# Eight experts with whole fp32 products of 96 tokens in four column blocks, a ring of 17, and expert 0 always first

## What was changed

Places stay eight, even ones wide, odd ones narrow, but a wide place now holds 96 tokens (HOLD) and takes plain fp32 as well: three thirds of 32 tokens, each third over four blocks of 32 array columns, with 256 columns of a piece moving into each block (`side_by_side`). `up`, `turn` and `down` are shared by both widths. Pieces of w1 and w3 are laid out anew: a piece holds two blocks of the contraction for 1024 columns, 512 of w1 and 512 of w3, interleaved by 128. All splits of the experts' pieces, of `hsel` and of `actT` go, and with them their buffers; the room makes the experts' ring 17 slots, two of them over the mixers' buffer of rounded pieces.

silu and the product with it run on two stretches for a wide place (`sides`), and a wide result is copied to `yexp` in twelve pieces of 32 x 256, six by VectorE and six by ScalarE (`yexp_more`).

Expert 0 gets a key of a million, so it always stands in place 0. Its 42 loads have fixed addresses and go ahead of the wait for `placed`: four as the slots of `ring_a` come free in the output projection, the others after `out1b` is drained. The second pass keeps own columns (`overs`, OVER_PLACE), run on VectorE after the first choice.

The diff, cut to its core:

```diff
-RING, RING_EXPERT, RING_OVER = 5, 10, 7
-HIGH_MIX, HIGH_DENSE, HIGH_EXPERT, HIGH_OVER = 2, 4, 4, 3
+RING, RING_EXPERT, RING_OVER = 5, 17, 14
+HIGH_MIX, HIGH_DENSE = 2, 4
...
-PLACE_HOLDS = [P if wide else P // 2 for wide in WIDE]
+HOLD = 96
+THIRDS = HOLD // 32
+PLACE_HOLDS = [HOLD if wide else P // 2 for wide in WIDE]
+PLACE_MOST = [min(T, 2 * T // max(r, 1)) for r in PLACE_RANK]
+OVER_PLACE = list(range(EXPERTS)) + [p for p in range(EXPERTS) if PLACE_MOST[p] > PLACE_HOLDS[p] + HOLD]
...
-    put("key", -np.arange(8.0)[None, :])
+    put("key", np.where(np.arange(8) == 0, 1e6, -np.arange(8.0))[None, :])
...
+        for n in range(FIRST_EXPERT, FIRST_EXPERT + RING - 1):
+            load(n, n - RING)
         drained(sp, 1, "out1b")
+        for n in range(FIRST_EXPERT + RING - 1, FIRST_EXPERT + EXP_PIECES):
+            load(n, n - RING_EXPERT if n >= FIRST_EXPERT + RING_EXPERT else None)
         sp.wait_ge(sem("placed"), 1)
-        for i in range(EXPERTS):
+        for i in range(1, EXPERTS):
...
-        def wide_up(tag, first, k, g, e):
...
-                    a, last = parts(pb[b][:, :], (hsel_h[:, c, :], hsel_l[:, c, :]),
-                                    wparts(n0 + c // 4, c % 4, 512, slice(0, 512)), c == 0, c == KC - 1)
...
+        def side_by_side(bank0, lhsT, rhs, wide, first, last):
+            if wide:
+                for r in range(THIRDS):
+                    for q in range(4):
+                        ins = smm(pb[bank0 + r // 2][32 * q:32 * q + 32, 256 * (r % 2):256 * (r % 2) + 256],
+                                  lhsT[:, 32 * r:32 * r + 32], rhs[:, 256 * q:256 * q + 256], first and r % 2 == 0, last and r != 0)
+            else:
+                for half in range(2):
+                    ins = smm(pb[bank0][64 * half:64 * half + 64, :], lhsT[:, 0:64], rhs[:, 512 * half:512 * half + 512], first, last)
+            return ins
+
+        def up(tag, first, wide, k, g, e):
+            if g >= 2:
+                pe.wait_ge(sem(tag + "act"), k * EXP_GROUPS + (g - 1))
+            for c in range(KC):
+                n = first + 4 * g + c // 2
+                if c % 2 == 0:
+                    arrived(n, e)
+                ins = side_by_side(2 * (g % 2), hsel[:, c, :], raw(n).rearrange("p (k n) -> p k n", k=2)[:, c % 2, :],
+                                   wide, c == 0, c == KC - 1)
...
-            for j in range(4):
+            for j in range(THIRDS if wide else 2):
                 ins = nc.tensor.transpose(pb[6][:, j * P:j * P + P], act[:, g % 2, j * P:j * P + P], ident)
...
+                for i in range(2):
+                    b = 2 * c + i
+                    at = b if wide else 4 * (b // 4) + 2 * (b % 2) + b % 4 // 2
+                    ins = side_by_side(4, actT[:, at, :], raw(n).rearrange("p (k n) -> p k n", k=2)[:, i, :],
+                                       wide, b == 0, b == EXP_BLOCKS - 1)
...
+        def yexp_more(tag, s):
+            act_e.wait_ge(sem(tag + "down"), s + 1)
+            for r in range(THIRDS):
+                for q in range(2, 4):
+                    ins = a(yexp[32 * r:32 * r + 32, 256 * q:256 * q + 256],
+                            pb[4 + r // 2][32 * q:32 * q + 32, 256 * (r % 2):256 * (r % 2) + 256], ACT.Copy)
+            ins.then_inc(sem(tag + "yexp_more"), 1)
...
         places()
         choose_place(0)
+        overs()
```

More of the change, by code:

```diff
@@ L284, in build @@
     ring_a, ring_a_r = both("ring_a", [P, RING, PIECE])
+    placed_high = placed[0]
     high_a = place("high_a", [P, HIGH_MIX, PIECE], F32R)
@@ L432, in build @@
     top[0] = experts_at
[L433 to L436, removed]
+    sil, act = (area(2, 128 * THIRDS) for _ in range(2))
+    pick = area(TT, HOLD)
     pickg = area(TT, P)
@@ L1142, in gather @@
         def gather(tag, wide):
-            width = P if wide else P // 2
+            width = HOLD if wide else P // 2
             for b in range(2):
@@ L1196, in wide_down @@
             for c in range(EXP_BLOCKS // 2):
                 n = first + 4 * EXP_GROUPS + c
-                pe.wait_ge(sem("split_lo"), SPLIT_NO[n] if e is None else e * EXP_PIECES + SPLIT_NO[n])
+                arrived(n, e)
                 if c % 2 == 0:
[L1200 to L1242, removed]
[L1243 to L1249 removed]
+                    pe.wait_ge(sem(tag + "actT"), k * EXP_GROUPS + (c // 2 + 1))
@@ L1279, in expert @@
             for g in range(2, EXP_GROUPS):
-                up(g)
-                turn(g - 1)
+                up(tag, first, wide, k, g, e)
+                turn(tag, wide, k, g - 1)
             if after is not None:
@@ L1285, in expert @@
                 gather(tag, after)
-            turn(EXP_GROUPS - 1)
+            turn(tag, wide, k, EXP_GROUPS - 1)
             if s is not None:
                 pe.wait_ge(sem(tag + "added"), s * 4 + 4)
-            if wide:
-                wide_down(tag, first, o, e)
-            else:
-                narrow_down(tag, first, o)
+            down(tag, first, wide, k, e)
         route()
@@ L2247, in expert @@
                 if g == 4:
                     following()
-                if g < EXP_GROUPS:
-                    lo(4 * g + 2)
-                    if s is not None and g == 2:
-                        add(tag, s, 1)
-                    lo(4 * g + 3)
-            if wide:
-                actT_low(tag, o, EXP_GROUPS - 1)
-            for j in range(4 * EXP_GROUPS + 2, EXP_PIECES):
-                lo(j)
         def choose_place(i):
             if i < EXPERTS:
-                at = slice(i, i + 1)
-                choose("main_", WIDE[i], column(of_place, at), column(of_place, at, 2), column(of_place, at, 4))
+                choose("main_", WIDE[i], slice(i, i + 1))
@@ L2356, in lay_out @@
         for g in range(EXP_GROUPS):
-            for w in (f["moe_w1"][0, e], f["moe_w3"][0, e]):
-                n = columns(n, w[:, 512 * g:512 * g + 512])
+            for side, w in enumerate((f["moe_w1"][0, e], f["moe_w3"][0, e])):
+                v = w[:, 512 * g:512 * g + 512].reshape(4, 2, P, 4, P).transpose(0, 2, 1, 3, 4)
+                pieces[n:n + 4].reshape(4, P, 2, 4, 2, P)[:, :, :, :, side, :] = v
+            n += 4
         n = rows(n, f["moe_w2"][0, e])
```

301 lines of the change are left out of this document (128 added, 173 removed).

## The computation

```python
def swiglu(t, w1, w3, w2):
    return (jax.nn.silu(t @ w1) * (t @ w3)) @ w2

def moe_swiglu(h, router, w1, w3, w2):
    t = h.reshape(b * s, d)                                # 256 x 1024
    top_v, top_i = lax.top_k((t @ router), 2)              # 2 of 8 experts a token
    gate = sum(one_hot(top_i, 8) * softmax(top_v))
    for e in range(8):                                     # w1, w3: 1024 x 3584; w2: 3584 x 1024
        y = y + gate[:, e:e + 1] * swiglu(t, w1[e], w3[e], w2[e])
```

## Baseline

| | us |
|---|---|
| median of 3 runs | 1806.81 (1806.36 to 1812.59) |
| the profiled execution | 1807.4 |
| its span, first to last instruction | 1805.6 |
| TensorE busy | 1686.7 (93%) |
| VectorE busy | 1010.3 (56%) |
| ScalarE busy | 758.5 (42%) |
| transfers | 472.29 MB, mean 262 GB/s |

### Profiler output for the unedited kernel

One profiled execution on the slowest core, in us unless ns is written; L12 is line 12 of the kernel. 1 busy time (PEld: TensorE's weight loads), 2 busy tenths in 40 slices (PEclk: granted clock), 3 DMA queues, 4 the chain that ended last, 5 costly groups with the idle time before them and its releaser, 6 DMA issues.

```text
span 1805.6 us, 24280 instructions
## 1 busy us (share of the span) xinstructions
PE 1686.7 (93%) x9958; PEld 1308.1 (72%) x9958; DVE 1010.3 (56%) x1180; ACT 758.5 (42%) x829; POOL 28.2 (2%) x17
## 2 busy tenths in 40 slices
PE   6999989899998999999789998899979999799996
PEld 6977777699987977686678863688637876378761
DVE  4657773645635756774579710896118861188601
ACT  4544513544524544513367500675016640267310
POOL 0000020000000000110000000000000000000000
PEclk9989999999999989999889999999999999999998
DMA  6423302354653423303099999998999899998996
GB/s 263 164 85 129 137 24 94 137 192 179 240 190 138 157 93 123 117 26 115 12 398 414 355 415 427 426 379 344 425 427 421 343 382 424 426 415 339 385 426 274
DMA packets 65264, 472.29 MB, mean 262 GB/s; under 512 B 7232, under 2 KB 7232, under 8 KB 8320
## 3 DMA queue, kind: packets, MB, share of 16 engines
q1 hardware_dynamic: 64784, 469.06, 65.6%
q0 software_dynamic: 368, 1.65, 0.2%
HBM read 469.63 MB, written 1.05 MB: 261 GB/s over the span
## 4 chain that ended last, share of the span: by engine, by line
PE 80%; DVE 10%; DMA 6%; ACT 3%; issue 2%; SPq 0%; DVEq 0%; ACTq 0%
PE bank L556 67%; DVE arena L1663 3%; DMA ring_a<-stream 3%; DMA ring_b<-stream 2%; DVE ring_a_r L1663 2%; PE bank L1149 1%; ACT high_a L1339 1%; PE bank L916 1%; DVE xn L1663 1%; DVE arena L1669 1%; PE bank L1162 1%; PE bank L909 1%; PE bank L831 1%; PE bank L773 1%; PE bank L1192 1%
## 5 line engine op out<-in xcount | busy, mean ns | idle before, releaser
L1663 DVE TENSOR_TENSOR ring_a_r<-ring_a,high_a 128x2048 fp32r<-128x2048 f32 x124 | 282.4, 2289 | 157.8 <-ACT high_a L1339 157.4
L1339 ACT ACTIVATE high_a<-ring_a 128x2048 fp32r<-128x2048 f32 x124 | 236.1, 1914 | 156.6 <-PE bank L556 121.2
L556 PE MATMUL bank<-hT_h,ring_a_r 128*128 128x256 f32 (+1 forms) x592 | 169.0, 285 | 0.0
L556 PE MATMUL bank<-high_a,hT_h 128*128 128x512 f32 (+1 forms) x416 | 164.6, 396 | 0.8 <-issue 0.8
L556 PE MATMUL bank<-ring_a,arena 128*64 128x256 f32 (+1 forms) x1008 | 156.7, 409 | 8.5 <-issue 4.7
L1595 ACT ACTIVATE hT<-bank 128x512 f32<-128x512 f32 (+1 forms) x56 | 27.5, 490 | 317.1 <-PE bank L556 317.1
L556 PE MATMUL bank<-ring_a_r,hT_h 128*128 128x512 f32 (+1 forms) x416 | 159.8, 384 | 0.0
L556 PE MATMUL bank<-high_a,hT_l 128*128 128x512 f32 (+1 forms) x416 | 159.6, 384 | 0.0
L1663 DVE TENSOR_TENSOR hT<-hT,bank 128x512 f32<-128x512 f32 (+1 forms) x56 | 31.0, 554 | 201.7 <-ACT hT L1595 201.7
L1663 DVE TENSOR_TENSOR ring_a_r<-ring_a,high_expert 128x2048 fp32r<-128x2048 f32 x43 | 97.3, 2287 | 79.3 <-ACT high_expert L1339 79.1
L556 PEld LDWEIGHTS bank<-ring_a,arena 128*64 128x64 f32 (+1 forms) x1008 | 85.4, 144 | 72.3 <-issue 42.9
(11 more groups left out here) (340 smaller groups left out, 3294.2 us busy)
## 6 DMA issues: line engine op xcount, KB each, us to landing
ring_a<-stream SPq DMA_DIRECT2D x277, 1024.0 KB, 6.6
ring_b<-stream SPq DMA_DIRECT2D x166, 1024.0 KB, 9.5
consts<-const SPq DMA_DIRECT2D x1, 1266.5 KB, 7.5
resid<-x SPq DMA_DIRECT2D x1, 1024.0 KB, 4.9
y<-xn SPq DMA_DIRECT2D x2, 512.0 KB, 2.6
smalls<-small SPq DMA_DIRECT2D x1, 824.5 KB, 11.0
smalls<-small POOLq DMA_DIRECT2D x1, 824.5 KB, 6.9
arena<-final_g POOLq DMA_DIRECT2D x1, 512.0 KB, 4.3
```

Of the source, the lines that this page charges most:

```text
L556: ins = mm(o, lhsT, rhs, start=start, stop=stop)
L1339: a(high(n), raw(n), ACT.Copy).then_inc(sem("split_hi"), 1)
L1663: return v.tensor_tensor(o, i0, i1, op)
```

## Expected

TensorE was taken to bound most of the kernel, with loads close behind. Places of 808.3 us and borders of 2.1 run from 912.5 to 1722.9; a 15.0 tail and 1.8 over the span give 1739.7, said as 1740, range 1723 to 1796.

## Measured

The edit saved 3.0% of the run time.

The changed kernel took 1755.05 us (median of four runs, 1752.18 to 1756.41) against 1809.7 for the kernel before, timed beside it: a ratio of 0.970, with a 95% interval of 0.969 to 0.972. The prediction was 1740, range 1723 to 1796. The profiled execution of after took 1752.18 us with a span of 1750.4.

The account below looks back on a forecast made before the run.

Parts of the forecast that it names:

- Four column blocks at 0.216 us a four: Wide places' products: four records in four column blocks run at once in 0.216 us; 72.6 us going up, 36.3 down.
- the wall: Rival: four column blocks don't stream at once; 0.288 us a four gives 1885 us, 0.432 gives 2175; chance 0.17.
- the sequencer's limit: Rival: TensorE's sequencer can't send a record every 54 ns; no change, 1807 us at 62 ns; chance 0.04.
- the friction: Rival: fours at 0.226 to 0.244 us, from staggered starts or frequent weight loads; 1760 to 1796 us; chance 0.09.
- Places: Time per expert on TensorE: 116.9 us for the first wide place, 119.0 for later wide ones, 83.6 for narrow ones.
- Start: Expert 0's loads no longer wait for the routing; the experts' first product comes at 911.1 instead of 915.2 us.
- Edits at nothing: Splits, silu pieces, result copies and overs() on ScalarE and VectorE cost nothing, covered by gathers or TensorE groups.
- The second pass stays off: Wide places of 96 tokens hold all tokens; the rival that they don't: about 3060 us, chance 0.01.
- TensorE sets the end, by about 9 us: End of the experts: loads finish at 1714 us, TensorE at 1722.9, so TensorE decides the time.
- The load term: Expert weight loads: 427 GB/s, 2.456 us a piece, from 884.1 us, ending at some 1704, or 1714 with the ring's hold.
- The hold in expert 0: During expert 0 the full ring holds the loads back by some 10 us, moving their end to 1714 us.
- the loads set the end: Rival: 1723 us if no load ever waits, about 1742 at 421 GB/s; within the forecast's range, no chance of its own.

Follow-up runs that it names:

- half of each piece: The changed kernel with only the first half of each piece loaded in experts 1 to 7, TensorE's work the same: 1734.75 us.
- aligned slots: The changed kernel with 416 unused bytes behind the constants, so every ring slot begins on a multiple of 256 bytes: 1745.51 us, ratio 0.9652.

## Review

### Why the prediction was right on the gain and wrong on the limit

- *Four column blocks at 0.216 us a four*: right. 10.50 / 48 = 0.219 with a group's end, and 0.217 in the down part: the run of 704 records less a narrow group of 7.02, 36.39 us for 168 fours. Of the rivals, the wall (0.288 or 0.432), the sequencer's limit and the friction are refuted by the same row, and so is the 0.281 us a four named beside the first.
- *Places*: predicted 116.9, 119.0 and 83.6; measured 116.7, 119.0 and 83.2 wherever TensorE didn't wait. A group of 192 records came every 10.98 us (11 was named).
- *Start*: 911.1 predicted, 909.98 measured. The cold first group (1.4 us) did not come: two groups took 20.93 us, with the clock granted in full from 910 us on, where in the kernel before the stretch of the 12.57 us (1134 to 1147) had 0.87 of it. Nor did the seven borders (2.1 us); and the last place is 3 us shorter, as it has no next expert to gather. So TensorE needs 803.2 us for the 811.8 that were counted from 911.1.
- *Edits at nothing*: right as far as rows show. The chain has no VectorE or ScalarE in it between 910 and the last product; with half of each piece 0.8 us of them show, ahead of the last turn, which no gather covers.
- *Tail*: 15.0 predicted, 1735.83 to 1750.4 = 14.6.
- *The second pass stays off*: right, 443 loads.
- *"TensorE sets the end, by about 9 us"*: this step failed. Both its terms were off, in opposite ways: TensorE alone ends at 1713.2 and not 1722.9, and the loads end at 1733.8 and not 1714. The sign that the prediction named for this case, TensorE idle before pieces, is what the chain shows. That the time came within 15 us of the forecast is in part luck: the sum was TensorE's, 9.7 us too long, and the loads, which set the end, happened to end the last product only 12.9 us behind it.

The load term was short by 20 us:

- The rate: 420 for 427 GB/s is 2.497 us a piece for 2.456, and on the some 275 pieces behind expert 0's hold that is 11 us; aligned slots gave back 9.5 of the time. The prediction counted place_i and over_from as edits without cost and did not ask where the ring comes to lie.
- The half that is behind: the last 12.5 us run at half rate, so the last piece lands some 6 us later than the mean rate says.
- The hold in expert 0 was right: 10 us predicted; in after 960 to 1010 runs at 362 GB/s and 1010 to 1030 at 390, which is 9.3 us against 427.
- The remaining 3 us fit the instruction fetches: they hold engines for 83 us while the loads run, for 36 us (38 fetches) before, and 47 us more over 16 engines are 3 us, an estimate from these sums. It was not tried by itself.

The rival "the loads set the end" is what happened. Its price, 1742 at 421 GB/s, was 10 too low for the profiled execution (1752.18): it had the rate and the hold, but not the half that is behind (6), nor the last product, which now follows the last landing (2). What the change gave, then: 54.7 us, where TensorE alone would have given 1809.7 - 1734.75 = 75, or 80 with after's start.

### What to carry over

When a change takes work off the bounding engine, work out the second limit to the same precision as the first: here the loads ended 20.6 us behind TensorE's own end (1733.8 against 1713.2), and a 1.6% error in their rate was about half of that. A tensor that grows by a few words moves everything that is placed behind it; keep the destinations of large loads on multiples of 256 bytes, by padding, and look at the GB/s of a saturated window after each change of the layout. The kernel with 416 bytes of padding, 1745.51 us, is the fastest here that does the whole work (with at most four loads it takes the same, 1745.56).

### What the runs showed of the hardware that was not expected

- The rate of saturated loads of 8192 bytes a partition depends on where they begin in SBUF: 424 to 427 GB/s on a multiple of 256 bytes and 418 to 422 at 32, 96 or 128 past one (in 20 or 40 us windows; one window of 20 us at 128 past showed 423, and wide places with at most four loads under way had 420 and 414). It isn't so from the first moment: after's own loads ran at 429 GB/s in their first stretch, with 568 of 575 packets at 309 ns, and fell some 18 us after they began (some 14 us in the kernel without early loads).

```profile
892.00:903.00 11.00, 4.68 (x22) 4.49 (x21) 7.08 (x47) 1.49 (x2) 0.00 (x0) 0.50 1.01 429
1060.00:1100.00 40.00, 40.00 (x206) 15.91 (x204) 3.39 (x10) 2.62 (x7) 0.00 (x0) 1.00 1.01 421
```

Why the misplaced slots cost nothing there stays open.

- Eight of the 16 DMA engines fall behind the other eight by 12 to 15 us in 700 to 850 us of saturated loading (after, its aligned form, and the kernel without early loads: 1738 to 1753 at a share of 0.52).
- Four fp32 records in four blocks of 32 columns, 256 columns moving into each, take 0.217 us over a run of 672 records. With two blocks in use four take 0.434, and the gather's records of 128 columns on the whole array take 0.110 each (3.52 us for 32), which is 0.22 for 256: four in four blocks take as long as one does alone.
